# One decoder layer on 8 cores: the state-space scan as one pipeline of 16 chunk-group pairs, with branch A, q and attention issued between its steps, and the out-projections gathered behind it

**Profile.** One profiled execution on the slowest core, in us unless ns is written; L12 is line 12 of the kernel. 1 busy time (PEld: TensorE's weight loads), 2 busy tenths in 40 slices (PEclk: granted clock), 3 DMA queues, 4 the chain that ended last, 5 costly groups with the idle time before them and its releaser, 6 DMA issues.

```text
span 3546.1 us, 39072 instructions; the slowest of 8 cores (3527.7 to 3546.1 us)
## 1 busy us (share of the span) xinstructions
PE 2201.8 (62%) x11878; PEld 1039.8 (29%) x11878; DVE 1221.4 (34%) x2656; ACT 959.4 (27%) x2088; POOL 397.3 (11%) x407
## 2 busy tenths in 40 slices
PE   3668646775797468697944896797468722224213
PEld 1234323332343234243422342343233311011002
DVE  1222553212224532233355213225532213436651
ACT  1123442202234422123534212234432103320001
POOL 1000131000001310000032000001320000103330
PEclk8879867997898689898966997898679955555556
DMA  4987206994322013432300343322013245644556
GB/s 96 205 196 169 77 1 143 202 219 161 111 96 72 1 66 125 163 118 76 108 13 7 113 142 132 107 96 72 1 43 136 110 154 190 202 168 137 150 173 226
DMA packets 82331, 423.44 MB, mean 119 GB/s; under 512 B 8928, under 2 KB 9776, under 8 KB 53184
## 3 DMA queue, kind: packets, MB, share of 16 engines
q1 hardware_dynamic: 51392, 283.40, 22.6%
q0 software_dynamic: 30736, 137.56, 17.3%
HBM read 396.37 MB, written 82.16 MB: 135 GB/s over the span
## 4 chain that ended last, share of the span: by engine, by line
PE 45%; DMA 18%; DVE 15%; issue 10%; ACT 8%; POOL 2%; DVEq 1%; SPq 0%; ACTq 0%; POOLq 0%
PE ps L395 43%; DMA WRb<-wpk 9%; DMA WRb<-wsc 4%; DVE MG L409 3%; DVE sA L409 3%; DMA wsc<-WRb 2%; PE ps L398 2%; POOL HB L409 2%; ACT sB L406 1%; DVE acs L1112 1%; DVE Sf L409 1%; DVE ostg L424 1%; ACT Sf L406 1%; DMA X<-x_prompt 1%; ACT G L406 1%
## 5 line engine op out<-in xcount | busy, mean ns | idle before, releaser
L395 PE MATMUL ps<-G,WRb 128*128 128x512 bf16 (+2 forms) x6432 | 1199.2, 342 | 195.8 <-DMA WRb<-wsc 107.3
L395 PEld LDWEIGHTS ps<-G,WRb 128*128 128x128 bf16 x6432 | 540.1, 101 | 811.4 <-issue 276.1
L406 ACT ACTIVATE sA<-ps 128x512 f32<-128x512 f32 (+1 forms) x294 | 142.8, 486 | 706.2 <-PE ps L395 691.0
L395 PE MATMUL ps<-WRb,HB 128*128 128x512 bf16 x960 | 214.9, 386 | 31.6 <-DMA WRb<-wpk 20.4
L409 POOL TENSOR_TENSOR sB<-HB,hp 128x512 f32<-128x512 bf16 x64 | 66.6, 1041 | 1214.8 <-DVE xb L421 804.2
L406 ACT ACT_TABLE_LOAD x56 | 71.8, 1283 | 388.2 <-DVE eac L415 228.5
L398 PE MATMUL ps<-cstb,ynb 128*128 128x128 bf16 x256 | 35.0, 284 | 215.4 <-ACT ynb L406 159.4
L395 PE MATMUL ps<-WRb,G 128*128 128x512 bf16 (+3 forms) x728 | 143.3, 358 | 37.5 <-DMA WRb<-wpk 34.4
L409 DVE TENSOR_TENSOR HB<-sA,ps 128x512 bf16<-128x512 f32 x88 | 60.6, 688 | 276.4 <-PE ps L395 276.4
L398 PE MATMUL ps<-cstb,xnb 128*128 128x128 bf16 (+1 forms) x152 | 17.9, 292 | 203.3 <-DVE xnb L424 203.3
L406 ACT ACTIVATE junk<-X 128x1024 bf16<-128x1024 f32 (+1 forms) x53 | 56.0, 1056 | 324.6 <-DVE X L409 245.5
(11 more groups left out here) (194 smaller groups left out, 2837.9 us busy)
## 6 DMA issues: line engine op xcount, KB each, us to landing
WRb<-wsc SPq DMA_DIRECT2D x132, 1024.0 KB, 4.9
WRb<-wpk POOLq DMA_DIRECT2D x37, 1024.0 KB, 13.8
wsc<-WRb SPq DMA_DIRECT2D x33, 1024.0 KB, 8.6
WRb<-wsc SPq DMA_DIRECT2D x32, 768.0 KB, 5.1
WRb<-wsc SPq DMA_DIRECT2D x48, 512.0 KB, 4.3
WRb<-wsc SPq DMA_DIRECT2D x16, 1408.0 KB, 6.2
HB<-cache_k POOLq DMA_DIRECT2D x16, 1024.0 KB, 5.5
HB<-cache_v POOLq DMA_DIRECT2D x16, 1024.0 KB, 5.5
```

Of the source, the lines that this page charges most:

```text
L395: S.add("pe", lambda g: g.matmul(out, lhsT, rhs, start=start, stop=stop), reads=reads, writes=[pskey])
L406: S.add("act", lambda g: g.activation(out=out, in_=in_, func=func, scale=scale, **kw), reads=reads, writes=writes)
```

**Timings so far.**

| | before |
|---|---|
| time, median of 3 runs | 3553.78 us (3548.79 to 3646.74) |
| profiled execution, its own time | 3547.7 us |
| its span, slowest core | 3546.1 us |
| span of the 8 cores | 3527.7 to 3546.1 us |
| mean granted TensorE clock, by core | 0.769 to 0.773 |
| busy: PE | 2201.8 us (62%) |
| busy: PE weight load | 1039.8 us (29%) |
| busy: DVE | 1221.4 us (34%) |
| busy: ACT | 959.4 us (27%) |
| busy: GpSimd | 397.3 us (11%) |
| DMA | 423.44 MB, mean 119 GB/s |
| ACT table loads | 56, of 1283 ns |

**Computes.**

```python
def mixer_block(xn, mem_k, mem_v, sc_hist, ssm_hist, ssm_s0, ssd_fn, ...):
    sc_b, sc_c, sc_x, z, xbc, dt_raw, q, gates = jnp.split(xn @ w_in, splits, axis=-1)
    # A: short convolution
    conv_u, sc_new = causal_depthwise_conv(sc_c * sc_x, sc_hist, sc_conv_w)
    y_a = (sc_b * conv_u) @ w_sc_out
    # B: state-space scan, 32 heads x 64, state 128, 4 groups, chunks of 128 tokens
    xbc_c, ssm_conv_new = causal_depthwise_conv(xbc, ssm_hist, ssm_conv_w)
    xs, bm, cm = jnp.split(jax.nn.silu(xbc_c + ssm_conv_b), ...)
    y_ssd, ssm_new = ssd_fn(xs, dt, a, bm, cm, ssm_s0)
    y_ssd = (y_ssd + ssm_d[:, None] * xs).reshape(...) * jax.nn.silu(z)
    y_b = group_rmsnorm(y_ssd, ssm_norm_w, SSM_GROUPS) @ w_ssm_out
    # C: attention to 256 memory tokens, 4 heads x 256
    probs = jax.nn.softmax(einsum('blhd,bmhd->bhlm', qh, mem_k) * HEAD_DIM ** -0.5)
    y_c = einsum('bhlm,bmhd->blhd', probs, mem_v).reshape(...) @ w_attn_o
    g_a, g_b, g_c = jnp.split(jax.nn.sigmoid(gates), 3, axis=-1)
    return (g_a * y_a + g_b * y_b + g_c * y_c) @ w_merge_o, ...

x += mixer_block(rmsnorm(x), ...);  x += swiglu(rmsnorm(x), ...);  y = rmsnorm(x)
```

**Change tried.** The sample part follows the new weight layout and gathers its three out-projections behind its own recurrence. In the tile, the order becomes: norm; dt; xBC; z; the scan, as one pipeline over all 16 pairs of chunk and group, with a generator (`filler`) that issues pieces of branch A, then q, then attention between its steps; then, for each of 8 blocks of 128 output columns, gate and projection of A, of attention and of the scan, summed in yb. MG is gone; the scan's output has a tile of its own (YN), the probabilities too (PTt), and the ring has 12 pages. The scan has 5 fixed banks (one each for y, the term of the state, decay, the transposes and the state update), the filler the other 3. The state update is issued three steps behind its half-group instead of seven. The bodies that `filler` holds are those of the old branches A and C, but for the buffers (ats and G3 for sA, sB and G2) and the yields.

```diff
-    for br, (wo, gc0) in enumerate((("w_sc_out", C_G), ("w_attn_o", C_G + 2048))):
-        for h in range(2):
-            put(("o", br, h), [(wo, 0, 8, h * 512, 512)])
-            for q in range(2):
-                put(("g", br, h * 2 + q), [("w_in", 0, 8, gc0 + h * 512 + q * 256, 256)])
     for h in range(2):
...
-    for c in range(4):
-        put(("so", c), [("w_ssm_out", 0, 16, c * 256, 256)])
-        put(("gB", c), [("w_in", 0, 8, C_G + 1024 + c * 256, 256)])
+    for c in range(8):
+        put(("OA", c), [("w_sc_out", 0, 8, c * 128, 128), ("w_in", 0, 8, C_G + c * 128, 128),
+                        ("w_attn_o", 0, 8, c * 128, 128), ("w_in", 0, 8, C_G + 2048 + c * 128, 128)])
+        put(("OB", c), [("w_ssm_out", 0, 16, c * 128, 128), ("w_in", 0, 8, C_G + 1024 + c * 128, 128)])
...
-    MG = sb("MG", [128, 8, T])
+    YN = sb("YN", [128, 16, T], BF16)
+    PTt = sb("PTt", [128, 4096], BF16)
...
-    NPAGE = 16
+    NPAGE = 12
...
+    pool = [list(range(8))]
...
+            for cbk in range(4):
+                slab, wk = wload3("z", cbk)
+                for j in range(NS):
+                    b = nb()
+                    for k in range(8):
+                        mm(PS[b][:, :], G1[:, k, j * 128:(j + 1) * 128], slab[:, k, :], k == 0, k == 7, [wk] + xk, ("ps", b))
+                    act(zs_v[:, j, cbk * 512:(cbk + 1) * 512], PS[b][:, :], AF.Silu, [("ps", b), "HBphase1"], [("zs", j, cbk)])
+                    if cbk == 0 and j == 0:
+                        pq[-1][0]()
+                        pq[-2][1]()
+                    if cbk == 0 and j == 1:
+                        pq[-1][1]()
+
...
+        ats = [ostg[0][:, 0:512], ostg[0][:, 512:1024], ostg[1][:, 0:512], ostg[1][:, 512:1024]]
+        atk = [("at", q) for q in range(4)]
+
+        def filler():
+            S.add("dve", lambda g: g.memset(stat[:, 23:24], 0.0), writes=[("ostg", 0), ("ostg", 1)] + atk)
+            pend = [None]
...
+                act(ats[i], PS[b1][:, 0:Tn], AF.Copy, [("ps", b1)], [("at", i)])
+                yield 8
...
+                if pend[0]:
+                    pend[0]()
+                    yield 3
...
+                    act(G3[:, blk, 0:Tn], PS[b][:, 0:Tn], AF.Copy, [("ps", b)], [("G3", blk)], scale=1.0 / 16.0)
+                    yield 8
...
+        FILL = 24 * 8 + 8 * 3 + 64 + 8 * 4 + 8 * 2 + 8 * 2
+
+        def scan():
+            BY, BO, BL, BT_, BS = 0, 1, 2, 3, 4
+            pool[0] = [5, 6, 7]
+            NP = 16
...
+            def stageA(t):
+                p, half = t // 2, t % 2
+                j, g4 = jg(p)
+                li = t % 3
+                h0 = g4 * 8 + half * 4
+                mm(PS[BL][:, :], ident_b, fap(mneg_b, [[0, 4], [1, 128]]), True, False, ["cstb"], ("ps", BL))
+                mm(PS[BL][:, :], ident_b, fap(nbh4[:, j, h0:h0 + 1], [[1, 4], [0, 128]]), False, False, ["cstb", ("nbh", j)], ("ps", BL))
+                mm(PS[BL][:, :], ident_b, fap(nbl4[:, j, h0:h0 + 1], [[1, 4], [0, 128]]), False, False, ["cstb", ("nbh", j)], ("ps", BL))
+                for hh in range(4):
+                    h = h0 + hh
+                    mm(PS[BL][:, hh * 128:(hh + 1) * 128], fap(dtab[:, j, h:h + 1], [[0, 128]]), tri_b, False, hh == 3,
+                       [("dtab", j), "cstb"], ("ps", BL))
+                act(Lt[li][:].rearrange("p a b -> p (a b)"), PS[BL][:, :], AF.Exp, [("ps", BL)], [("Lt", li)])
+                tt("dve", MT[li][:], Lt[li][:], fap(CBs2[j % 2][:, g4, 0:1], [[0, 4], [1, 128]]), ALU.mult, [("Lt", li), ("CBs", j % 2)], [("MT", li)])
+
...
+            def YO(p):
+                j, g4 = jg(p)
+                i = p % 2
+                mm(PS[BO][:, :], CT[:, g4, j * 128:(j + 1) * 128], Sbf[:, g4 * 512:(g4 + 1) * 512], True, True,
+                   [("CT", g4), ("Sbf", g4)], ("ps", BO))
+                mm(PS[BS][:, :], Btok[:, j, g4, :], xddg[i][:], True, True, ["Btok", ("xddg", i)], ("ps", BS))
+                tt("pool", sB[i][:, :].rearrange("p (h q) -> p h q", h=8), xs_v[:, j, g4 * 512:(g4 + 1) * 512].rearrange("p (h q) -> p h q", h=8),
+                   fap(hp[:, 2, g4 * 8:g4 * 8 + 1], [[1, 8], [0, 64]]), ALU.mult, xsg(g4) + ["hp"], [("sB", i)])
+
...
+            fill = filler()
+            NU = 2 * NP + 6
+            state = {"due": 0.0, "done": 0.0}
+
+            def feed(share):
+                state["due"] += FILL * share / NU
+                while state["done"] < state["due"]:
+                    n = next(fill, None)
+                    if n is None:
+                        state["done"] = 1e9
+                        return
+                    state["done"] += n
+            CB(0)
+            for u in range(NU):
+                for p, f, d in ((u - 7, S5, 7), (u - 6, S4, 6), (u - 5, S3, 5), (u - 4, S2, 4), (u - 3, SU, 3)):
+                    if p % 2 == 0 and 0 <= p < 2 * NP:
+                        f(p // 2)
+                feed(0.5)
+                if u % 2 == 0 and 0 <= u - 2 < 2 * NP:
+                    YO((u - 2) // 2)
+                if u % 8 == 6 and u // 8 + 1 < 4:
+                    CB(u // 8 + 1)
+                if 0 <= u - 2 < 2 * NP:
+                    S1(u - 2)
+                if u < 2 * NP:
+                    if u % 2 == 0:
+                        prep(u // 2)
+                    stageA(u)
+                feed(0.5)
+            for n in fill:
+                pass
+            pool[0] = list(range(8))
+
...
+            for blk in range(8):
+                sa, wa = wload("OA", blk)
+                sbb, wb = wload("OB", blk)
+                for n, (wg, wkg, wo, wko, kch, src, key) in enumerate((
+                        (sa[:, 1024:2048], wa, sa[:, 0:1024], wa, 8, G2, "G2"),
+                        (sa[:, 3072:4096], wa, sa[:, 2048:3072], wa, 8, G3, "G3"),
+                        (sbb[:, 2048:3072], wb, sbb[:, 0:2048], wb, 16, YN, "YN"))):
+                    i = (blk * 3 + n) % 2
+                    bg = gate(wg, wkg)
+                    act(sA[i][:, 0:Tn], PS[bg][:, 0:Tn], AF.Sigmoid, [("ps", bg)], [("sA", i)])
+                    b = proj(wo, wko, kch, src, key)
+                    m = blk % 2
...
+        stageB1()
+        stageB2()
+        scan()
+        if last:
+            store_state()
+        out_stage()
...
```

More of the change, by code:

```diff
@@ L280, in build @@
     hp = sb("hp", [128, 3, 32])
-    cstf = sb("cstf", [128, 5, 128])
-    cstb = sb("cstb", [128, 5, 128], BF16)
+    cstf = sb("cstf", [128, 4, 128])
+    cstb = sb("cstb", [128, 4, 128], BF16)
     abc = sb("abc", [128, 32])
@@ L315, in build @@
     xddg = [xdd[:, 0:512], xdd[:, 512:1024]]
-    CBs = sb("CBs", [128, 4, 128], BF16)
+    CBs2 = [sb("CBs%d" % i, [128, 4, 128], BF16) for i in range(2)]
+    CBs = CBs2[0]
     Lt = [sb("Lt%d" % i, [128, 4, 128], BF16) for i in range(2)]
@@ L536, in tile @@
         norm_transpose(X, 128, NS, 0, G1, "X", Tn)
[L538 to L643, removed]
-                    pendc[0] = trpart
-            pendc[0]()
-            ptk = [("PT", j, hpv) for j in range(NS) for hpv in range(2)]
-            for h in range(4):
-                for dblk in range(2):
-                    b = nb()
-                    for mc in range(2):
-                        mm(PS[b][:, 0:Tn], Vb[:, mc, h * 256 + dblk * 128:h * 256 + (dblk + 1) * 128], PT[:, h, mc, 0:Tn],
-                           mc == 0, mc == 1, ["Vb"] + ptk, ("ps", b))
-                    cp(ev_eng(), G3[:, 2 * h + dblk, 0:Tn], PS[b][:, 0:Tn], [("ps", b)], [("G3", 2 * h + dblk)])
-            S.add("dve", lambda g: g.memset(stat[:, 22:23], 0.0), writes=ptk + ["HBphase1"])
-            out_proj_and_merge(1, G3, [("G3", c) for c in range(8)], "mid")
@@ L657, in branchB, with stageB1 @@
-        def branchB():
-            for cbk in range(4):
-                slab, wk = wload3("z", cbk)
-                for j in range(NS):
-                    b = nb()
-                    for k in range(8):
-                        mm(PS[b][:, :], G1[:, k, j * 128:(j + 1) * 128], slab[:, k, :], k == 0, k == 7, [wk] + xk, ("ps", b))
-                    act(zs_v[:, j, cbk * 512:(cbk + 1) * 512], PS[b][:, :], AF.Silu, [("ps", b), "HBphase1"], [("zs", j, cbk)])
+        def stageB1():
             slab, wk = wload3("dt")
@@ L719, in branchB, with stageB2 @@
             proj_fm([("xbc", q) for q in range(6)], 8, 4, G1, Tn, xk, cons_xbc)
-            pq[-1][0]()
-            pq[-2][1]()
-            pq[-1][1]()
-            xsk = [("xs", c) for c in range(16)]
-            st4 = junk[:].bitcast(F32)
-            eac4 = st4[:, 0:256].rearrange("p (j c) -> p j c", j=4)
-            dsd4 = st4[:, 256:384].rearrange("p (j c) -> p j c", j=4)
-            nbias4 = st4[:, 384:512].rearrange("p (j c) -> p j c", j=4)
+            for cbk in range(4):
[10 more added lines that the diff above has]
+                        pq[-1][1]()
+        st4 = junk[:].bitcast(F32)
+        eac4 = st4[:, 0:256].rearrange("p (j c) -> p j c", j=4)
+        dsd4 = st4[:, 256:384].rearrange("p (j c) -> p j c", j=4)
```

(135 more changed lines are left out.)

236 lines of the change are left out of this document (101 added, 135 removed).

**Outcome.** Change in run time: -3.1%.

The kernel after took 3438.6 and 3446.2 us where the kernel before took 3548.8 to 3557.1 us: a ratio of 0.969, with a 95% interval of 0.965 to 0.973. (Two more executions of it, 3597.9 and 3600.0 us, had the cores of one die at a lower clock and are left out.) It is faster, by some 110 us; 3200 us, 354 us less, were forecast.

The account below looks back on a forecast made before the run. The prediction took DVE (121 us) and PE (some 130 to 150 us) to bound the merged work, with waits above. Sum: 3553.8 - 300 (tiles 1 to 3) - 60 (tile 0) + 5 (sample part), about 3200 us, range 3090 to 3340.

Parts of the forecast that it names:

- the right sign: Whole kernel: faster by over 2% was given 0.93, within 2% 0.04, slower 0.03.
- the joint stretch: Tiles 1 to 3: scan, branch A, q and attention issued together, 165 us instead of 266, 100 us less for a tile.
- wait chains: In the scan with filler: three chains of in-order engines, with single banks, keep the time above the DVE and PE bounds.
- 38 steps where four drained chunks make 56: In each tile's scan: one pipeline over all pairs runs 38 steps instead of 56; no separate time given.
- The doubt about single banks: In the scan: steps wait for their exp through one decay bank, stretch stays 266 us; with other losses 3610 us; slower 0.03.
- The smaller terms: Tile 0: 60 us less, weights filling idle DMA; sample part: near zero, at worst 20 us, entered as 5 us more.

**Why the prediction was wrong.**

**It named the right mechanism and the right sign.** The forecast was that branch A, q and attention, which took 48 and 54 us of their own, would run in the gaps of a scan that keeps PE busy for 70 of 164 us, and make the kernel faster by over 2%. With the scan left as one pipeline but the filler put behind it again, the kernel took 3571 to 3601 us, so the interleaving gives 35 us a tile, and all of the gain of tiles 1 to 3; the rest of the change gives none together (669.9 us a tile against 668.6).

**The step that failed is the length of the joint stretch.** It was put at 165 us, from the busy times (PE 130 to 150, DVE 121) with a margin for "wait chains" of 15 to 35 us over PE's part. Busy times were right: 141 and 119 us. The stretch took 226 us, and PE was idle for 85 of them, two to six times that margin, and the gain was 101 us over tiles 1 to 3 where 300 were forecast. The forecast divided work by engines; what set the pace was the order in the queues.

**The main cause of the lost gain, as far as it is found, is a closed relay between two in-order queues.** In each pair of chunk and group PE reaches the transposes of the pair's normalised output (ynb) and waits for ScalarE's scaled copy; that copy stands in ScalarE's queue behind the exp of decay terms that PE issues only after the transposes of the pair before. PE idles 63.6 us in a tile's stretch there, and a pair takes 12.4 us although it holds less than 9 us of PE and 8 of DVE. With the transposes alone issued one step later, PE's idle time before them over the whole span went from 254 us to 4 us and the kernel took 3323 to 3344 us: 109 us less, as much again as the whole change had brought. That is 27.5 of the 66 us a tile by which the forecast missed in tiles 1 to 3. The wait is not the filler's: with the filler behind the scan the later transposes still gave 69 us (3585 to 3516).

**The part was visible before.** The profile of the kernel before has PE idle for 50.3 us ahead of the same transposes in the scan of one tile. The forecast quoted this row as the reason why there were gaps to fill. It was a reason why they could not all be filled: work issued between the steps enters the same queues, and what stands in PE's queue between the transposes and the next decay matmuls, or in ScalarE's between the exp and the scaled copy, lengthens the relay. The filler, about 5 us of PE a pair (48 + 32.5 us before, over 16 pairs), added 12.4 - 9.9 = 2.5 us to it; half was hidden, half was not.

**"38 steps where four drained chunks make 56" was no gain.** It took for granted that a step stays as long. In the single pipeline, without the filler, each pair waits 4 to 5 us for the transposes, and it takes 9.9 us; in the chunked scan, drains included, 9.3 us.

**The doubt about single banks was half right, one lock later.** Three fixed banks lost their double in the change. Two banks for the decay alone changed nothing (3435 to 3464 us). With the first wait gone, the next was for the banks of y and of the state's term, which DVE's operations on the pair before still read: 37 us a stretch with the filler, 53.5 us without. Issuing these matmuls at the end of a step gave 3306 to 3318 us, 25 us less than late transposes alone; two banks each, without filler, took the pace from 8.7 to 7.7 us and the kernel from 3516 to 3451 us. With the filler, two banks each left it one bank, and the kernel took 3423 us: the wait went there. Both locks opened, a tile takes 602 us, 67 us less than before; the forecast was 100 less. So of the 66 us a tile missed, 33 came back, 27.5 with the first wait and 5.7 with the second, and 33 stay open. What holds them (a pace of 10.5 us, with DVE busy 130 of 195 us and PE 135) was not isolated; PE still waits there 27 us for ScalarE's reads of the one decay bank, 12.6 us for DVE in attention and 9.8 us for the operations on y.

**The smaller terms.** Tile 0 gained 25.6 us, not 60: its joint stretch of 228 us has the relay as well, with DMA at a share of only 0.38. The sample part lost 17.6 us, not 5: PE waits 135.8 us for weights there, 120.7 before. That this comes from the ring of 12 pages or from the gathered projections was not tried apart. Of the 246 us that the sum missed, 199 lie in tiles 1 to 3, 34 in tile 0, 13 in the sample part.

The Trainium skill, on its page "Perfetto Trace Analysis", section "Optimization Strategy", says of consistent bubbles, the same gap again and again, that they can mean that SBUF or PSUM is short of room for the next tile. The trace has such a bubble, 4.0 us in a pair on average (63.6 us over 16); here it was not one of banks (a second bank for the decay left the time at 3435 to 3464 us, and the bank of the transposes was free 4.2 us before they started): the place of an instruction in its queue moved it, and only the second bubble was one of banks. The same section advises to interleave regimes whose most contended engines differ; this case agrees, at 35 us a tile, and shows the limit.

**What to carry to other kernels.**

Before adding work to the gaps of a software pipeline, follow one round of it through the queues: if an engine waits at instruction X for another whose next item waits for what stands behind X, the pace is the sum of both, whatever is put between, and X should be issued a step later before anything is filled in. Here the two help each other: the later transposes alone gave 69 us, the filler between the steps alone 143 us (3585 to 3442), and both 251 us (3585 to 3334). Divide idle time by rounds; a wait of much the same length in every round points to such a loop. When one is opened, look for the next: a bank whose readers are issued at the head of the step that overwrites it is the same loop in PSUM.
